# Order of the delta rule's decay steps, the state-space scan and the state-space tap products

**Profiler page.** How to read it: one execution, slowest core, us unless ns; L and a number is a source line. 1 busy time by engine, 2 the same in 40 slices (tenths; PEclk the granted TensorE clock), 3 DMA queues, 4 the chain that set the end, 5 groups by cost and what they waited for, 6 DMA issues and landing times.

```text
span 1797.2 us, 26995 instructions
## 1 busy us (share of the span) xinstructions
PE 1771.0 (99%) x11384; PEld 1575.0 (88%) x11384; DVE 1043.2 (58%) x1218; ACT 827.9 (46%) x914; POOL 77.8 (4%) x145
## 2 busy tenths in 40 slices
PE   8999999999999999999999999999998999999998
PEld 8998797887999899987978879998888976889996
DVE  4545466987655455454669776555676535645553
ACT  4554355563654445543555636445123124545542
POOL 0000000000000000000000001000471100000000
PEclk9999999999999999999999999999999999999999
DMA  7537255444655645372554447856254313346371
GB/s 258 187 110 283 92 178 165 151 153 143 226 177 188 210 159 187 110 283 92 180 165 152 153 142 212 189 191 218 95 165 80 100 65 122 136 148 208 113 281 58
DMA packets 194331, 293.13 MB, mean 163 GB/s; under 512 B 9298, under 2 KB 128884, under 8 KB 194244
## 3 DMA queue, kind: packets, MB, share of 16 engines
q1 hardware_dynamic: 191988, 287.72, 47.6%
q0 software_dynamic: 1936, 4.14, 2.0%
q10 hardware_dynamic: 320, 0.01, 0.0%
HBM read 289.49 MB, written 2.36 MB: 162 GB/s over the span
## 4 chain that ended last, share of the span: by engine, by line
PE 92%; DVE 4%; DMA 2%; issue 1%; ACT 1%; ACTq 0%; DVEq 0%; SPq 0%
PE acc L233 23%; PE acc L234 23%; PE acc L235 23%; PE acc L280 3%; PE acc L216 2%; DMA ring<-in_ffn_w_in 2%; PE acc L3084 1%; PE acc L486 1%; PE acc L2775 1%; PE acc L201 1%; PE acc L262 1%; PE turn L368 1%; PE acc L1337 1%; PE turn L1442 1%; PE turn L361 1%
## 5 line engine op out<-in xcount | busy, mean ns | idle before, releaser
L453 DVE TENSOR_TENSOR w_lo<-ring,w_hi 128x2048 fp32r<-128x2048 f32 x160 | 362.0, 2290 | 209.2 <-ACT w_hi L449 208.9
L233 PE MATMUL acc<-xT_hi,w_hi 128*128 128x256 f32 x1680 | 477.0, 284 | 1.9 <-DVE w_lo L453 1.1
L235 PE MATMUL acc<-xT_hi,w_lo 128*128 128x256 f32 x1680 | 476.3, 284 | 0.0
L234 PE MATMUL acc<-xT_lo,w_hi 128*128 128x256 f32 x1680 | 476.3, 284 | 0.0
L449 ACT ACTIVATE w_hi<-ring 128x2048 fp32r<-128x2048 f32 x160 | 301.1, 1911 | 144.5 <-PE acc L235 99.8
L233 PEld LDWEIGHTS acc<-xT_hi,w_hi 128*128 128x128 f32 x1680 | 323.1, 192 | 3.1 <-DVE xT_lo L386 1.8
L235 PEld LDWEIGHTS acc<-xT_hi,w_lo 128*128 128x128 f32 x1680 | 323.1, 192 | 0.0
L234 PEld LDWEIGHTS acc<-xT_lo,w_hi 128*128 128x128 f32 x1680 | 323.1, 192 | 0.0
L233 PE MATMUL acc<-w_hi,hT_hi 128*128 128x512 f32 x440 | 172.7, 393 | 0.0
L235 PE MATMUL acc<-w_hi,hT_lo 128*128 128x512 f32 x440 | 171.6, 390 | 0.0
L234 PE MATMUL acc<-w_lo,hT_hi 128*128 128x512 f32 x440 | 171.5, 390 | 0.0
(11 more groups left out here) (553 smaller groups left out, 2957.4 us busy)
## 6 DMA issues: line engine op xcount, KB each, us to landing
ring<-in_ffn_w_in SPq DMA_DIRECT2D x88, 1024.0 KB, 5.9
ring<-in_w_in SPq DMA_DIRECT2D x52, 1024.0 KB, 5.1
ring<-in_ffn_w_out SPq DMA_DIRECT2D x44, 1024.0 KB, 6.1
ring<-in_w_branch SPq DMA_DIRECT2D x12, 1024.0 KB, 5.0
ring<-in_w_out SPq DMA_DIRECT2D x12, 1024.0 KB, 4.9
ring<-in_w_gate SPq DMA_DIRECT2D x11, 1024.0 KB, 5.1
ring<-in_w_up SPq DMA_DIRECT2D x11, 1024.0 KB, 6.7
ring<-in_w_down SPq DMA_DIRECT2D x11, 1024.0 KB, 6.0
```

Of the source, the lines that this page charges most:

```text
L233: pe.matmul(o, a_hi, wh, start=start, stop=False)
L234: pe.matmul(o, a_hi, wl, start=False, stop=False)
L235: return pe.matmul(o, a_lo, wh, start=False, stop=stop)
L453: vec.tensor_tensor(w_part(w_lo, r), raw_part(c0, r), w_part(w_hi, r).bitcast(F32), ALU.subtract).then_inc(f.lo, 1)
```

**Starting point.**

| | before |
|---|---|
| time, median of 3 | 1798.86 us |
| span of the profiled execution | 1797.2 us |
| TensorE busy | 1771.0 us (99%) |
| VectorE busy | 1043.2 us (58%) |
| ScalarE busy | 827.9 us (46%) |
| GpSimd busy | 77.8 us (4%) |
| TensorE's share of the chain that ended last | 92% |

**Reference program.**

```python
def _gated_delta_rule(q, k, v, g, beta):          # chunks of 64 tokens
    g_cum = jnp.cumsum(g, axis=-1)
    decay = jnp.exp(jnp.where(causal, g_cum[..., :, None] - g_cum[..., None, :], -jnp.inf))
    ...
def _s5(u, a_re, a_im, b_re, b_im, c_re, c_im, d, log_dt):
    ...
    _, _, x_re, x_im = lax.associative_scan(combine, (la_re, la_im, bu_re, bu_im), axis=0)
    y = (jnp.einsum("tbgp,gcp->btgc", x_re, c_re.astype(f))
         - jnp.einsum("tbgp,gcp->btgc", x_im, c_im.astype(f)))
    return y + d.astype(f) * u
def _mixer(xn, ...):
    o = _gated_delta_rule(q, k, v, g, beta)
    ...
    y = _s5(u, ...)
    y = jax.nn.gelu(y.reshape(bsz, t, S5_WIDTH)).astype(dt_)
    y = y * jax.nn.sigmoid(y @ s5_w_glu + s5_b_glu)
    return jnp.concatenate([o, y], axis=-1) @ w_out
def _cross_attn(hn, mem, ...):
    k = (mn @ w_xk)
    v = (mn @ w_xv)
    ...
```

**Patch.** On VectorE the part of the scan's program behind the two scan instructions becomes a function of its own, `s5_scanned_vec`, run behind the decay steps. On TensorE the 32 tap products leave `s5_y_pe` for `s5_y_taps_pe`, which takes the wait on `k_ld` and the waits on the PSUM banks along and runs ahead of `dn_turn_pe`; the decay sums (`dn_cs_pe`) run ahead of the three parts of `fill`.

```diff
--- before.py
+++ after.py
@@ -2424,6 +2424,8 @@
                 vec.wait_ge(s5.vec, 3 + i)
                 vec.tensor_tensor_scan(zsc[:, i].rearrange("p k j -> p (k j)"), mag8.rearrange("p k j -> p (k j)"),
                                        zin[:, i].rearrange("p k j -> p (k j)"), 0.0, ALU.mult, ALU.add).then_inc(s5.vec, 1)
+
+        def s5_scanned_vec(vec):
             vec.wait_ge(s5.vec, 5)
             vec.tensor_tensor(tv[:, 0], zsc[:, 0], rot_c, ALU.mult).then_inc(s5.vec, 1)
             vec.tensor_tensor(tv[:, 3], zsc[:, 0], rot_s, ALU.mult).then_inc(s5.vec, 1)
@@ -2445,14 +2447,18 @@
 
         SCAN = 16
 
-        def s5_y_pe(pe, between):
+        def s5_y_taps_pe(pe):
             pe.wait_ge(k_ld, 16 * LC)
-            pe.wait_ge(s5.vec, SCAN)
             for h in range(2):
                 wait_acc_free(pe, G_Y, h)
                 o = acc[bank(G_Y, h)]
                 for n in range(16):
                     pe.matmul(o[:, n * NC:(n + 1) * NC], tt[:, 16 * h + n, :], u_s5[:, 16 * h + n, :], start=(n == 0), stop=False)
+
+        def s5_y_pe(pe, between):
+            pe.wait_ge(s5.vec, SCAN)
+            for h in range(2):
+                o = acc[bank(G_Y, h)]
                 between()
                 for i, q in enumerate((qr, qi)):
                     if i == 1 and h == 0:
@@ -3122,9 +3128,9 @@
             s5_taps_pe(pe)
             z2_left_pe(pe, 0)
             z2_left_pe(pe, 1)
-            fill(2)
             dn_cs_pe(pe)
-            fill(1)
+            fill(3)
+            s5_y_taps_pe(pe)
             dn_turn_pe(pe)
             fill(1)
             s5_y_pe(pe, lambda: fill(1))
@@ -3226,6 +3232,7 @@
             ab_vec(vec)
             s5_scan_vec(vec)
             dn_cs_vec(vec)
+            s5_scanned_vec(vec)
             dn_turn_vec(vec)
             dn_turn2_vec(vec)
             dn_kk_vec(vec)
```

**Forecast.** TensorE was taken to bound the stretch. A 3.6 us longer wait, 1.8 us more for taps and about 2 us regained by transposes were summed as 1 to 4 us slower: 1801.0 us, range 1797.0 to 1804.5 us.

**Outcome.** New time over old: 1.0054, so slower.

The changed kernel takes 1809.91 us (median of 5 runs, 1807.49 to 1812.59) against 1799.66 us before (5 runs, 1798.59 to 1804.44). The ratio is 1.0054 with a 95% interval of 1.0037 to 1.007: some 10 us slower, clear of the noise. Of 23 runs of the kernel before that were taken beside the experiments, 17 took 1797.85 to 1802.57 us at a mean granted TensorE clock of 0.997 or 0.998, and 6 took 1804.67 to 1806.63 us at 0.993 or 0.994; each trace shown here is of one run.

What follows compares the result with a forecast made beforehand.

Steps and rivals of the forecast that it cites:

- The direction and the releaser: TensorE before the taps: the wait on VectorE goes, one for the tap matrix replaces it; kernel 1 to 4 us slower.
- the new wait: TensorE ahead of the taps: waits until 1376.2 us for the tap matrix, 8.8 us instead of 5.2, losing 3.6 us.
- The step that failed: TensorE's clock after the wait: taps at half speed take 1.8 us more, transposes regain about 2 us.
- The 1.8 us: Taps behind the new wait: estimated extra time from running at the half clock granted after the old wait.
- No second wait: VectorE's work behind the transposes starts 12 us later but is still ready before TensorE asks for its result.
- The way to a faster time: Tap matrix landing by 1367 us: the whole 5.2 us wait goes, with 2 us of half clock; about 1791.5 us.

**Why the prediction missed the size.**

**The main cause.** The tap products were moved to a place where their matrix has not landed. TensorE idles 9.80 us there for the last of eight loads, 4.63 us more than its old wait for VectorE (5.17 us), and then runs the 32 taps on end at a granted clock of 0.50, in 13.86 us instead of 7.04 us. Less the 2.0 us that the work behind regains, that is the 9.4 us by which the changed stretch grew, out of about 10 us measured. With the taps put back behind the transposes, and all else of the change kept, the time was that of before (1801.57 us, ratio 1.0001, 0.9989 to 1.0013); with the taps ahead and VectorE's old order it was that of the changed kernel (1809.73 us, ratio 1.0052, 1.003 to 1.0074).

**The direction and the releaser were right.** I said that the wait on VectorE would go and a longer one for the tap matrix take its place, since TensorE takes its instructions in order. The trace shows just that. I put the new wait at 8.8 us; it measured 9.80 us, as the last load took 16.4 us to land and not 15.5 us.

**The step that failed is the clock's.** I wrote: "after the new one the taps take that half speed, an estimated 1.8 us more, while the transposes, 4.81 us before, regain about 2 us". So the clock came out near zero. With the longer wait, 3.6 us, the terms as written add up to 3.4 us, or 1802.3 us; the forecast of 1801.0 us stood below its own sum. The taps took 6.82 us more and the transposes regained 0.27 us. The 1.8 us came from the kernel before, where the clock came back to 1.00 some 4 us after the wait; but there TensorE ran transposes after the wait, and I carried that time over to taps. In the changed kernel the clock stayed at 0.50 through 13.67 us of taps and rose only some 4 us into the transposes behind them.

The wait is not the only thing that cost clock. Filling the wait with unread products, so that the taps started at 1.00, brought the time to 1804.97 us (ratio 1.0026, 1.0013 to 1.0038); even then the clock fell about 5 us into the taps, with no idle time before. With one 256-column product behind every fourth tap as well, in one run, it stayed at 1.00. Which property of the taps lowers the clock, no run separated. The trace of the kernel before held the sign, and the prediction passed it over: there the clock fell near 1393.7 us, right behind the second half of the taps, with TensorE busy since 1372.59 us. The key parts and state products that were slow for it took 1.77 us less in the changed kernel, a gain that the prediction did not have.

A clock lost in a wait is a known pattern. The Trainium skill, in "TensorE: Matmul & The Clock Gate", section "HAM oscillation — how this bites in real kernels", tells of a loop in which waiting for DMA drops TensorE to its lower clock, so that each next batch starts slow. The trace agrees: the granted clock went from 1.00 to 0.50 in the 9.80 us wait. The runs here show besides that a busy TensorE can lose the clock.

**No second wait was right.** I expected VectorE's work behind the transposes to be done before TensorE asks for it. The second transposes started at 1411.04 us without idle time ahead of them.

**The way to a faster time did not come to pass.** I had said that the whole wait would go if the tap matrix landed by about 1367 us; the loads were issued as before and the last landed at 1378.8 us. Nor is the VectorE half of the change a gain by itself: with the taps back behind them, the transposes started at once, but stopped for 4.32 us after 16 of the 24, because VectorE now copies them out of PSUM behind the scan's second half. The old 5.17 us wait had moved and not gone.

**What to carry to other kernels.**

Before moving work forward into an idle piece, look up when its last operand lands, not only when its engine is free: an in-order engine that waits there holds back everything behind it, here 24 transposes whose inputs were ready some 12 us before the wait ended. When a kernel's idle time or order changes, price the clock with rows of the instructions that will run after the wait, not of those that ran there before, and look in the old trace for places where it fell without idle time. And where one engine's order is changed to release another sooner, follow that engine's next consumer too: the released work here needed the same VectorE a moment later.

**What the hardware showed that was not expected.**

The granted clock fell to 0.50 (1.2 GHz) in a TensorE that had not idled: after 9.66 us of 256-column products at 1.00, a run of 32-column tap products alone was at 1.00 until about 1381.9 us, 4.9 us after its start, and at 0.50 from there to its end at 1386.14 us. It also fell near 1386.4 us when transposes stood ahead of the taps, and near 1393.7 us in the kernel before, behind the second half of its taps; by then TensorE had been busy for 8.7 and 21.1 us without a break. Adding work that nothing reads nearly paid for itself here: eight products of 256 columns between the taps lengthened taps and transposes together by 0.3 us (13.33 us against 13.03 us), because the rest ran at 1.00.
